# Down weights of a mixture of experts begun from GpSimd's queue, gate and up weights from SyncE's

**Profiler page.** How to read it: one execution, slowest core, us unless ns; L and a number is a source line. 1 busy time by engine, 2 the same in 40 slices (tenths; PEclk the granted TensorE clock), 3 DMA queues, 4 the chain that set the end, 5 groups by cost and what they waited for, 6 DMA issues and landing times.

```text
span 1467.4 us, 17353 instructions
## 1 busy us (share of the span) xinstructions
PE 1401.3 (95%) x6581; PEld 582.3 (40%) x6581; DVE 511.7 (35%) x1092; ACT 217.6 (15%) x401; POOL 67.5 (5%) x66
## 2 busy tenths in 40 slices
PE   5999999998999999999999999999999999999995
PEld 2544555554445733333333333333333333333331
DVE  5033896863222432332332233213312332233125
ACT  2021232112002120110111110101111111011112
POOL 1001600132000000000000000000000000000000
PEclk9999999999999999999999999999999999999998
DMA  9422254349738379999999999999999999999992
GB/s 391 133 86 101 112 150 122 138 130 333 285 149 351 136 297 423 429 427 428 428 428 428 429 429 428 429 428 429 429 428 429 428 428 428 429 429 429 428 428 102
DMA packets 61578, 487.70 MB, mean 332 GB/s; under 512 B 8246, under 2 KB 30070, under 8 KB 32730
## 3 DMA queue, kind: packets, MB, share of 16 engines
q1 hardware_dynamic: 59226, 482.35, 79.9%
q0 software_dynamic: 1152, 4.19, 0.8%
q10 hardware_dynamic: 1152, 0.52, 0.1%
HBM read 482.93 MB, written 4.08 MB: 332 GB/s over the span
## 4 chain that ended last, share of the span: by engine, by line
DMA 38%; PE 32%; DVE 2%; issue 1%; ACT 0%; SPq 0%; DVEq 0%
DMA ring<-in_w_gate_up 38%; PE ps L1560 15%; PE ps L1601 5%; PE ps L1385 2%; PE ps L1507 2%; PE ps L1538 1%; PE ps L923 1%; PE ps L924 1%; PE ps L1553 1%; PE ps L927 0%; PE ps L1338 0%; PE ps L1373 0%; PE ps L1226 0%; PE ps L1493 0%; PE ps L1515 0%
## 5 line engine op out<-in xcount | busy, mean ns | idle before, releaser
L1560 PE MATMUL ps<-ring,z 128*64 128x512 f32 x2048 | 451.4, 595 | 21.7 <-DMA ring<-in_w_gate_up 21.7
L1560 PEld LDWEIGHTS ps<-ring,z 128*64 128x64 f32 x2048 | 142.2, 137 | 328.6 <-issue 277.1
L2168 DVE TENSOR_SCALAR actT<-ps 128x512 f32<-128x512 f32 x32 | 22.1, 691 | 609.6 <-PE ps L1560 609.6
L1601 PE MATMUL ps<-ring,z 128*64 128x512 f32 x1024 | 226.8, 595 | 0.0
L1601 PEld LDWEIGHTS ps<-ring,z 128*64 128x64 f32 x1024 | 72.2, 137 | 150.8 <-issue 146.5
L944 PE MATMUL ps<-ring,actT 128*128 128x512 f32 (+1 forms) x208 | 107.1, 597 | 1.9 <-DMA ring<-in_w_in 1.9
L945 PE MATMUL ps<-ring,actT 128*128 128x512 f32 (+1 forms) x208 | 105.1, 587 | 0.0
L1507 PE MATMUL ps<-z,actT 128*64 128x512 f32 x384 | 88.6, 596 | 0.6 <-DVE actT L2109 0.6
L1538 PE MATMUL ps<-z,aT 128*128 128x512 f32 x128 | 67.3, 627 | 2.8 <-ACT z L852 1.2
L2138 DVE TENSOR_TENSOR xr<-xr,z 128x512 f32<-128x512 f32 (+1 forms) x80 | 63.8, 797 | 2.7
L2130 DVE TENSOR_TENSOR z<-ps,z 128x512 f32<-128x512 f32 x64 | 44.1, 689 | 47.6 <-PE ps L1538 47.5
(11 more groups left out here) (342 smaller groups left out, 1220.0 us busy)
## 6 DMA issues: line engine op xcount, KB each, us to landing
ring<-in_w_gate_up SPq DMA_DIRECT2D x128, 2048.0 KB, 23.7
ring<-in_w_down SPq DMA_DIRECT2D x64, 2048.0 KB, 20.6
ring<-in_w_in SPq DMA_DIRECT2D x12, 2048.0 KB, 7.5
ring<-in_w_ada SPq DMA_DIRECT2D x11, 2048.0 KB, 10.4
ring<-in_w_out SPq DMA_DIRECT2D x2, 2048.0 KB, 9.3
z<-in_cache_kT SPq DMA_DIRECT2D x40, 64.0 KB, 1.8
z<-in_w_ada SPq DMA_DIRECT2D x1, 2048.0 KB, 19.2
z<-in_cache_ikT SPq DMA_DIRECT2D x64, 32.0 KB, 2.1
```

Source lines behind the costliest of these rows:

```text
L1560: done = nc.tensor.matmul(bank(q // 2)[64 * (q % 2):64 * (q % 2) + 64, :], lhs, ring3[k // 2][:, (k % 2) * 2048 + q * BANK:(k % 2) * 2048 ...
L1601: done = nc.tensor.matmul(bank(2)[64 * q:64 * q + 64, :], lhs, ring3[4 + k // 4][:, (k % 4) * D + q * BANK:(k % 4) * D + (q + 1) * BANK], ...
```

**Timings so far.**

| | us |
|---|---|
| median of 3 runs (lowest, highest) | 1465.42 (1462.25, 1466.71) |
| the profiled execution's own time | 1469.4 |
| its span in the trace | 1467.4 |
| TensorE matmul busy | 1401.3 (95%) |
| VectorE busy | 511.7 (35%) |
| ScalarE busy | 217.6 (15%) |
| GpSimd busy | 67.5 (5%) |
| DMA moved | 487.70 MB, mean 332 GB/s |

**Task.**

```python
logits = einsum('td,de->te', x, w_router) + b_router
top_val, top_idx = lax.top_k(logits, 4)
gates = softmax(top_val)
# for each expert e and its tokens:
gu = x[toks] @ w_gate_up[e] + b_gate_up[e]      # w_gate_up[e]: 1024 x 2048
g = minimum(gu[:, :1024], 7.0)
u = clip(gu[:, 1024:], -7.0, 7.0)
act = (u + 1.0) * (g * sigmoid(1.702 * g))
y = act @ w_down[e] + b_down[e]                 # w_down[e]: 1024 x 1024
# y, weighted with the gate, is added to the token's row
```

**Change tried.** A function `chunk` takes the queue and, where wanted, another semaphore. In the loop over experts 1 to 31, SyncE starts chunks 0 to 3 only. GpSimd gets a loop of its own that starts chunks 4 and 5, with the same conditions on `chunk_used`, and they signal two semaphores that were used earlier, once each, by GpSimd's gathers. TensorE waits on these for the down chunks of experts 1 to 31. Expert 0, and the further blocks behind the branch, are loaded by SyncE as before.

```diff
+        def chunk(q, e, k, landed=None):
+            landed = chunk_here[k] if landed is None else landed
+            if k < 4:
+                return q.dma_start(ring3[k], a["w_gate_up"][bass.ds(e, 1), k * 256:(k + 1) * 256, :].rearrange(
+                    "a (p i) n -> (a p) (i n)", i=2)).then_inc(landed, 16)
+            r = (k - 4) * 512
+            return q.dma_start(ring3[k], a["w_down"][bass.ds(e, 1), r:r + 512, :].rearrange(
+                "a (p i) n -> (a p) (i n)", i=4)).then_inc(landed, 16)
...
             with sp.Fori(1, NE) as e:
-                for k in range(6):
+                for k in range(4):
                     sp.wait_ge(chunk_used, e * 6 + (k - 5))
-                    chunk(e, k)
+                    chunk(sp, e, k)
...
+            with pool.Fori(1, NE) as e:
+                for k in range(4, 6):
+                    pool.wait_ge(chunk_used, e * 6 + (k - 5))
+                    chunk(pool, e, k, gathered[2 + k])
...
+                n_of_pool = not base and not (sums and s == 0)
                 for k in range(8):
                     if k % 4 == 0:
-                        pe.wait_ge(chunk_here[4 + k // 4], here)
+                        if n_of_pool:
+                            pe.wait_ge(gathered[6 + k // 4], here)
+                        else:
+                            pe.wait_ge(chunk_here[4 + k // 4], here if sums else here - 16 * (NE - 1))
```

More of the change, by code:

```diff
@@ L474, in _ @@
             load_bias_rows(6, 8)
[L476 to L483, removed]
             for k in range(4):
-                chunk(0, k)
+                chunk(sp, 0, k)
             sp.dma_start(bdn[0:NE], a["b_down"]).then_inc(late_here, 16)
             sp.wait_ge(wo_mm, 4)
-            chunk(0, 4)
+            chunk(sp, 0, 4)
             sp.wait_ge(wo_mm, KT)
             sp.dma_start(bgu, a["b_gate_up"]).then_inc(late_here, 16)
-            chunk(0, 5)
+            chunk(sp, 0, 5)
             sp.wait_ge(h2_done, 2)
@@ L1544, in combine, with expert @@
                     last.then_inc(cmb_mm, 1)
-            def expert(p, s, buf, here, first, last, sums):
+            def expert(p, s, buf, here, first, last, sums, base):
                 n = p * 2 + s
@@ L1605, in expert, with pair @@
                         done.then_inc(chunk_used, 1)
-            def pair(p, buf, here, first, last, sums=False):
-                expert(p, 0, buf, here, first, False, sums)
-                expert(p, 1, buf, here + 16, first, last, sums)
+            def pair(p, buf, here, first, last, base, sums=False):
+                expert(p, 0, buf, here, first, False, sums, base)
+                expert(p, 1, buf, here + 16, first, last, sums, base)
             def experts(count, base):
@@ L1619, in experts @@
                 p0, pairs = base // 2, count // 2
-                pair(p0, 0, 16 * (base + 1), True, False, base == 0)
+                pair(p0, 0, 16 * (base + 1), True, False, base, base == 0)
                 with pe.Fori(0, (pairs - 2) // 2) as i:
-                    pair(i * 2 + (p0 + 1), 1, i * 64 + 16 * (base + 3), False, False)
-                    pair(i * 2 + (p0 + 2), 0, i * 64 + 16 * (base + 5), False, False)
-                pair(p0 + pairs - 1, 1, 16 * (base + count - 1), False, True)
+                    pair(i * 2 + (p0 + 1), 1, i * 64 + 16 * (base + 3), False, False, base)
+                    pair(i * 2 + (p0 + 2), 0, i * 64 + 16 * (base + 5), False, False, base)
+                pair(p0 + pairs - 1, 1, 16 * (base + count - 1), False, True, base)
                 gate_transpose(p0 + pairs - 1)
```

**Outcome.** New time over old: 1.0059, so slower.

| | before | after |
|---|---|---|
| median, us (lowest, highest; runs) | 1465.08 (1462.25, 1466.71; 4) | 1474.65 (1473.52, 1476.41; 4) |
| the profiled execution's own time, us | 1469.4 | 1476.41 |
| its span in the trace, us | 1467.4 | 1474.7 |

The kernel became slower: ratio 1.0059, 95% interval 1.0039 to 1.0079, which is 5.7 to 11.6 us. Timed again beside other runs of the kernel before (1465.26 us) it took 1474.3 us, ratio 1.0065 (1.0037 to 1.0093).

A forecast was written before the change was run, and what follows sets the result against it. Bytes over DMA rate were taken to bound the part from 700 us on. Last gate and up data 8 us later, less about 1 for the last down chunk, gave +7 us: 1472 us, range 1464 to 1483.

The forecast's parts named there:

- The rate does not change: From 700 us on: the 16 DMA engines have no idle time at 428 to 429 GB/s, so a second queue leaves the rate.
- It is the order and not the queue: Experts' weight transfers: only landing order moves; down chunks share the engines with gate and up chunks needed sooner, +7 us net.
- Each queue gets half: While both queues carry weights: if each gets half, down chunks finish about 3.6 us after their own expert's gate and up.
- The last gate and up data come 8 us later: Last expert: last gate and up chunk lands some 1.8 us before all weights end, not 9.8, so about 8 us later.
- The last down chunk costs about 1 us before the change, and this is given back: Last expert's down matmuls: the last down chunk costs about 1 us now, which is taken off the 8 us loss.
- Before the last expert only the buffer that is ahead changes: Experts before the last: sharing only changes which buffer is ahead; nearly all of the 8 us shows behind the last one.

**Why the prediction was right, and where two steps were wrong.**

The prediction was 1472 us, 7 us slower, range 1464 to 1483; measured were 1474.65 and 1474.3 us, 9 to 10 us slower. The main cause is the one named in it: with two queues the down chunks take engine time from gate and up chunks that TensorE needs sooner, and nothing is gained for it, since the engines were full. The last of the gate and up data came 6.7 and 8.3 us later in the two profiled executions, and with only two of the 62 down transfers moved to GpSimd the kernel took 1475.41 us, as much as with all of them.

- **The rate does not change: right.** The prediction held that the 16 DMA engines have no room left and a second queue moves no more. They moved 428 GB/s from 700 to 800 us against 429 before, at a share of 1.01 in both. The Trainium skill, page "DMA: Bandwidth & Descriptors", section "Issuing engines are not separate DMA queues", says that transfers begun by different engines run on the same 16 DMA engines and interleave; this agrees with the equal rates.
- **It is the order and not the queue: right.** With all six chunks begun by GpSimd in the order of need the kernel took 1467.45 us against 1466.24 beside it (0.7 to 4.1 us by the interval). With the last expert's two down chunks alone begun by GpSimd it took 1475.41 us, 9.2 us above. With one of the two down chunks moved, it took 1470.78 us, 4.5 us above, about half the loss.
- **Each queue gets half: right.** In a stretch with both at work GpSimd's had 53.1% and SyncE's 48.9% of the engines, in another 50.9% and 50.0%.
- **The last gate and up data come 8 us later: right in size.** In the two profiled executions of the changed kernel they were 6.7 and 8.3 us later than before, counted from the first gate and up matmul. All weights together end about where they did: in the 3 us windows that start 917.0 us after the first gate and up matmul, shown below, the rate is 180 GB/s before and 273 GB/s after, which is 0.54 and 0.82 MB, so at 428 GB/s the transfers end 0.7 us later. Of the 6.7 us some 6 are therefore the order, where the prediction had 8.
- **The last down chunk costs about 1 us before the change, and this is given back: wrong.** It cost nothing. In the kernel before the page counts 0.0 us of idle time ahead of the down matmuls, and from 1438.02 us on, before they start at 1438.65, the engines move nothing (share 0.00 in the second window below). Its last down matmuls took 7.85 us instead of 7.04 because the granted clock had fallen (0.71 in that window). In both profiled executions of the changed kernel they took 7.04 us, so 0.8 us did come back, but by the clock, and that the size fits is luck. The clock moved more than this. In the first execution the down matmuls also began only 5.8 us later instead of 6.7, since it stayed full (1.00) where it had been at 0.81. In the second it was the other way round: behind the longer wait for the last chunk it fell, and they began 9.0 us later instead of 8.3.
- **Before the last expert only the buffer that is ahead changes: wrong.** The prediction placed the whole loss behind the last expert. With only the last expert's down chunks given back to SyncE the kernel took 1470.01 us against 1466.24, so 3.8 us stayed, and the trace shows TensorE 6.9 us behind two experts earlier. TensorE needs 28.1 us for an expert and the transfers 29.37, so it can win back only 1.3 us per expert. In the kernel before it runs ahead on the prefetched buffers and first waits for gate and up data 294 us after the first gate and up matmul; in the changed one it waits at 153 us, five experts sooner, and the lag grows from there: the tenth expert behind the first begins 289.2 us after the first gate and up matmul instead of 283.0. From then on it doesn't add up further. At the waits that both kernels have, from 418 us on, it is 6.0 to 7.2 us in the first execution. With the last six experts given back to SyncE TensorE went from 6.4 us behind to 0.9 over five experts (1.4 at the very last wait), and the kernel took 1467.74 us against 1465.26. The sum came out nearly right in spite of this step, since the lag of about 7 us stands at the end in either picture; a forecast from it for a mend at the last expert alone would have been wrong, as the 1470.01 us show.

The down matmuls on the page of the kernel before (L1601), with the idle time ahead of them:

```profile
L1601 PE MATMUL ps<-ring,z 128*64 128x512 f32 x1024 | 226.8, 595 | 0.0
```

The windows named above, before:

```profile
1435.02:1438.02 3.00, 2.61 (x8) 1.26 (x8) 2.55 (x5) 0.60 (x1) 0.00 (x0) 0.81 0.44 180
1438.02:1442.02 4.00, 4.00 (x13) 1.09 (x14) 1.84 (x3) 0.00 (x0) 0.00 (x0) 0.71 0.00 0
```

and after:

```profile
1437.14:1440.14 3.00, 2.51 (x12) 0.92 (x14) 0.00 (x0) 0.00 (x0) 0.00 (x0) 1.00 0.64 273
```

The chain's rows that show the first wait, before:

```profile
786.88 25.23 DMA ring<-in_w_gate_up
```

and after:

```profile
648.32 24.99 DMA ring<-in_w_gate_up
673.36 3.68 PE ps L1566 x16
```

A wait ends at 786.88 + 25.23 = 812.1 before, 294 us after 518.02 (the start of the first gate and up matmul), and at 673.36 after, 153 us after 520.14 (the same start).

What stays open: the first trace of the changed kernel has 5.2 us of loss from the first gate and up matmul on (949.4 to 954.6 us) and the second one 8.2 (957.6), the times 9 to 10 with an interval of 5.7 to 11.6. The part ahead of the experts is unchanged work; it took 518.0 us before, 520.1 and 518.6 in the changed kernel and 514.4 to 516.3 in the five variants. Whether the change moves that part was not settled.

**What to carry to other kernels.**

When the DMA engines are full, as here at 428 GB/s, a second queue raises no rate; it only changes the order in which bytes land, and the buffer that is needed next then shares the engines with one that is needed later. Keep the transfers of such a stage in one queue, in the order of need. (To hold back the later ones in a second queue would be another way; no run here tried it.) And count lateness by what the waiting engine can win back per round: here 1.3 us of 29.4, so a lag of 7 us takes more than five rounds to go.

**What the runs showed of the hardware that was not expected.**

- GpSimd's software queue sustained the same rate as SyncE's hardware queue for these 2 MB transfers: 85.72 MB in 200 us through either, with 0.53 us of GpSimd's time for each issue. The whole kernel with all of them through GpSimd's was 0.7 to 4.1 us slower.
- A shorter time from issue to landing went with a slower kernel: 18.3 us for gate and up against 23.7.
- When the engines had run dry, early in the experts, the first down chunk came later from GpSimd. The windows from 20 to 40 us after the first gate and up matmul, before:

```profile
538.02:558.02 20.00, 20.00 (x95) 6.37 (x95) 4.27 (x11) 1.18 (x2) 0.00 (x0) 1.00 0.97 397
```

and after:

```profile
540.14:560.14 20.00, 20.00 (x95) 6.37 (x95) 4.28 (x11) 1.18 (x2) 1.12 (x2) 1.00 0.93 383
```

14 GB/s less over 20 us is 0.28 MB, or 0.7 us at 428 GB/s, as much as the transfers end later; in three other executions in which GpSimd begins both down chunks of these experts the same window has 381 to 383 GB/s. That the later issue is the cause is not shown. GpSimd's first issue stood at 545.44 us, 25.3 us after the first gate and up matmul; SyncE's, before, at 542.78, 24.8 us after it. The Trainium skill, page "DMA: Bandwidth & Descriptors", section "Specifications", gives about 1 us to the first byte for GpSimd's path and 0.6 us for SyncE's, which has the sign of this gap; no run here measures that time by itself.
- The waits for gate and up data are uneven with two queues: 0.45 to 2.85 us each in the first execution and some experts without one, where before they were 0.92 to 1.09 at every expert from the second wait on.
- The length of the wait alone didn't decide whether the granted clock fell. Behind one of 3.15 us and one of 2.82 us it did, and 16 matmuls took some 5.3 us instead of 3.65; behind one of 2.84 us in the same execution as the 2.82 it stayed full:

```profile
1144.55 5.35 PE L1566 MATMUL ps<-ring,z 128*64 128x512 f32 x16 [2.82 <-DMA ring<-in_w_gate_up]
...
1320.78 3.65 PE L1566 MATMUL ps<-ring,z 128*64 128x512 f32 x16 [2.84 <-DMA ring<-in_w_gate_up]
```
